# A joined first layer norm and modulation, nested branches for the extra expert blocks, and another layout of the down matrices

**Trace summary.** The page is one execution under the profiler, slowest core; times in us unless marked ns, Lnnn a source line. Parts: engine busy times, 40 slices in busy tenths (PEclk is TensorE's granted clock), DMA queues, the critical chain, the costliest instruction groups (busy, mean ns, idle before and its releaser), DMA issues.

```text
span 741.5 us, 10794 instructions
## 1 busy us (share of the span) xinstructions
PE 617.3 (83%) x4458; PEld 392.8 (53%) x4458; DVE 327.8 (44%) x592; ACT 135.0 (18%) x356; POOL 103.2 (14%) x144
## 2 busy tenths in 40 slices
PE   3679999899998798999754999888888878878494
PEld 2459999676765564454443655444444444435241
DVE  2463361655524552375675245433333333343248
ACT  1442351334343053011120100000000000000100
POOL 3000000100001202000012233322222222222100
PEclk9979999999998587999955899988999999989797
DMA  8981330003009798501499599999999999996243
GB/s 301 369 220 58 66 114 2 14 1 114 1 3 383 257 384 213 197 29 42 170 364 356 196 408 408 408 405 407 406 408 408 408 400 398 402 399 267 77 187 117
DMA packets 75899, 181.03 MB, mean 244 GB/s; under 512 B 22164, under 2 KB 26108, under 8 KB 75844
## 3 DMA queue, kind: packets, MB, share of 16 engines
q1 hardware_dynamic: 65220, 163.39, 59.5%
q0 software_dynamic: 7936, 14.09, 5.5%
q10 hardware_dynamic: 2688, 2.77, 1.1%
HBM read 176.25 MB, written 14.45 MB: 257 GB/s over the span
## 4 chain that ended last, share of the span: by engine, by line
PE 48%; SPq 25%; DVE 11%; DMA 8%; issue 4%; ACT 3%; DVEq 0%; ACTq 0%; POOLq 0%
SPq L431 24%; PE bank L941 9%; PE bank L1175 7%; PE bank L1279 6%; PE bank L1008 6%; PE bank L1297 3%; DMA ring<-in_moe_w_up_dram 3%; DMA ring<-in_ada_w_dram 2%; PE bank L895 2%; PE bank L990 2%; DMA x_tok<-in_x_sample_dram 2%; PE bank L1138 1%; PE bank L1061 1%; PE bank L1142 1%; PE bank L1032 1%
## 5 line engine op out<-in xcount | busy, mean ns | idle before, releaser
L1279 PE MATMUL bank<-late_w,xT 128*64 128x256 f32 x672 | 88.5, 423 | 19.8 <-DMA late_w<-in_moe_w_up_dram 15.9
L1279 PEld LDWEIGHTS bank<-late_w,xT 128*64 128x64 f32 x672 | 55.1, 152 | 59.3 <-DMA late_w<-in_moe_w_up_dram 26.5
L1279 PE MATMUL bank<-ring,xT 128*64 128x256 f32 x480 | 65.6, 435 | 16.9 <-DMA ring<-in_moe_w_up_dram 15.1
L1759 DVE COPY xT<-bank 128x512 f32<-128x512 f32 x36 | 24.7, 692 | 124.1 <-PE bank L1265 123.7
L1279 PEld LDWEIGHTS bank<-ring,xT 128*64 128x64 f32 x480 | 39.6, 157 | 47.2 <-DMA ring<-in_moe_w_up_dram 23.9
L838 ACT ACTIVATE sgl<-bank 128x128 f32<-128x128 f32 x36 | 10.0, 278 | 250.0 <-PE bank L1279 250.0
L601 POOL DMA_INDIRECT expert_rows<-ye,dsti x36 | 36.6, 1016 | 125.1 <-DVE ye L1778 125.1
L594 POOL DMA_INDIRECT xg<-h_scratch,srci x38 | 38.9, 1025 | 105.7 <-PE bank L1265 94.1
L1775 DVE SCALAR_TENSOR_TENSOR S<-bank,modrt,S 128x512 f32<-128x512 f32 x36 | 27.0, 751 | 37.3 <-PE bank L1297 37.3
L1297 PE MATMUL bank<-late_w,hT 128*64 128x512 f32 x168 | 40.7, 604 | 1.2 <-issue 1.2
L1008 PE MATMUL bank<-ring_r,h_high 128*128 128x512 f32 (+1 forms) x140 | 38.4, 415 | 0.0
(11 more groups left out here) (309 smaller groups left out, 883.3 us busy)
## 6 DMA issues: line engine op xcount, KB each, us to landing
ring<-in_ada_w_dram SPq DMA_DIRECT2D x22, 1024.0 KB, 10.3
late_w<-in_moe_w_gate_dram SPq DMA_DIRECT2D x21, 1024.0 KB, 16.5
late_w<-in_moe_w_up_dram SPq DMA_DIRECT2D x21, 1024.0 KB, 20.1
late_w<-in_moe_w_down_dram SPq DMA_DIRECT2D x21, 1024.0 KB, 19.9
ring<-in_moe_w_down_dram SPq DMA_DIRECT2D x15, 1024.0 KB, 20.1
ring<-in_moe_w_gate_dram SPq DMA_DIRECT2D x15, 1024.0 KB, 16.4
ring<-in_moe_w_up_dram SPq DMA_DIRECT2D x15, 1024.0 KB, 20.2
ring<-in_w_in_dram SPq DMA_DIRECT2D x7, 1024.0 KB, 6.0
```

What stands on the lines that cost most here:

```text
L1279: mm = pe.matmul(bank[2 + a][f * C:(f + 1) * C, 0:2 * P], x, w[:, kk, f, :, :], start=(kk == 0), stop=(kk == KD - 1))
```

**Starting point.**

| | us |
|---|---|
| median of 3 runs | 745.6 |
| lowest and highest of them | 738.8, 747.38 |
| the profiled execution | 743.77 |
| its span (first to last instruction) | 741.5 |
| PE busy | 617.3 (83%) |
| VectorE (DVE) busy | 327.8 (44%) |
| ScalarE (ACT) busy | 135.0 (18%) |
| mean DMA rate over the span | 257 GB/s |
| mean granted TensorE clock | 0.894 |

**Reference program.**

```python
x = layer_norm(DEEPNORM_ALPHA * x + gt1 * mix, ln1_g, ln1_b)      # (v - mean) * rstd * g + b
h2 = x * (1 + sc2) + sh2
x = layer_norm(DEEPNORM_ALPHA * x + gt2 * hier_moe(h2, ...), ln2_g, ln2_b)

# hier_moe: each row picks 1 of 4 groups and 2 of its 8 experts
hid = silu(t @ w_gate[e]) * (t @ w_up[e])      # w_gate, w_up: 1024 x 256
y  += combine[e] * (hid @ w_down[e])           # w_down: 256 x 1024
```

**Modification.**

- The scale and shift of the first layer norm and of the modulation that follows are joined once for the prompt rows and once for the sample rows (`joined`): scale' = (1 + sc2) * g, shift' = (1 + sc2) * b + sh2. A row tile's h2 comes from the normalised x with one multiplication and one addition. The x that the last sum needs is multiplied by g and increased by b afterwards; for the last two tiles this stands in later places of VectorE's order. ScalarE's scaling of x waits for it, and so does the load of expert 4 (before: for the last h2).
- The tests for extra pairs are nested: a pair's test is made only if the pair before was taken. Within them the transposes of the next pair's rows and their evacuations stand between the steps of the present pair, and those of the first extra pair stand ahead of the first test.
- The rows of a down matrix are spread over the partitions as `(p f)` in place of `(f p)`: each partition reads two neighbouring rows, 8 KB, in place of two separate 4 KB rows. So that the hidden columns match, the gate and up products read their moving operand's columns in steps of two.

```diff
--- before.py
+++ after.py
@@ -267,7 +267,7 @@
         s_fin = [sem(f"final_rows{j}") for j in range(NT)]
         f_v, f_l, f_o = sem("final_var"), sem("final_rstd"), sem("final_out")
         y_part = sem("ye_parts")
-        x_al, pe_sum = sem("x_scaled"), sem("sums_done")
+        x_al, pe_sum, x_norm = sem("x_scaled"), sem("sums_done"), sem("x_normed")
         hotw_ready, pe_wtb, wsl_ready = sem("weight_onehots"), sem("weight_table_done"), sem("slot_weights")
         s_out, s_kv = sem("outputs_stored"), sem("caches_stored")
         at_zero = sem("A_zeroed")
@@ -345,7 +345,7 @@
             w = w[e] if isinstance(e, int) else w[bass.ds(e, 1)].rearrange("o a b -> (o a) b")
             if r < 2:
                 return w.rearrange("(h p k) n -> p h k n", h=2, p=P)
-            return w.rearrange("(f p) n -> p f n", p=P)
+            return w.rearrange("(p f) n -> p f n", p=P)
 
         def slot_view(n, kd):
             return slot(n).rearrange("p (k n) -> p k n", k=kd)
@@ -445,7 +445,7 @@
                         sp.wait_ge(*freed([m for m in range(N0) if PLACE[m] == p][-1]))
                 elif e < R:
                     if r == 0:
-                        sp.wait_ge(*((pe_y, NT), (h2_ready, NP), (h2_ready, NT))[e - 2])
+                        sp.wait_ge(*((pe_y, NT), (h2_ready, NP), (x_norm, NT))[e - 2])
                 elif r < 2:
                     sp.wait_ge(pe_gu[k], n)
                 else:
@@ -454,8 +454,9 @@
 
             sp.wait_ge(ov_ready, 1)
             pairs = sp.value_load(ovi[0:1, 0:1], min_val=0, max_val=NOV // 2)
-            for i in range(NOV // 2):
-                with sp.If(pairs > i):
+            with ExitStack() as taken:
+                for i in range(NOV // 2):
+                    taken.enter_context(sp.If(pairs > i))
                     for b in (E + 2 * i, E + 2 * i + 1):
                         k = b % R
                         e = sp.value_load(ovi[0:1, b - E + 1:b - E + 2], min_val=0, max_val=E - 1)
@@ -613,8 +614,9 @@
                     gather(e + 2, e % 2)
                 if e >= 2:
                     scatter(e - 2, e % 2)
-            for i in range(NOV // 2):
-                with pool.If(pairs > i):
+            with ExitStack() as taken:
+                for i in range(NOV // 2):
+                    taken.enter_context(pool.If(pairs > i))
                     for b in (E + 2 * i, E + 2 * i + 1):
                         if b + 2 < NBLK:
                             pool.wait_ge(pe_xe, b + 1)
@@ -815,6 +817,7 @@
             def scale_x(j):
                 r = ROWS[j]
                 x = x_tok[0:r, j, :]
+                act.wait_ge(x_norm, j + 1)
                 act.activation(x, x, ACT.Copy, scale=ALPHA).then_inc(x_al, 1)
 
             evac_gt2(0)
@@ -823,7 +826,7 @@
                     evac_h2(j - 1)
                 if j < NT:
                     rstd(j)
-                if j >= 1:
+                if 1 <= j < NP:
                     scale_x(j - 1)
                 if j == NT:
                     evac_gt2(1)
@@ -831,6 +834,8 @@
             act.wait_ge(r_ex0, 1)
             link(act.activation(rt[:, 0, 0:NT * NG], rt[:, 0, 0:NT * NG], ACT.Exp))
             act.activation(rs[:, 5, :], rs[:, 5, :], ACT.Exp).then_inc(r_ex, 1)
+            scale_x(NP - 1)
+            scale_x(NP)
 
 
             def silu(a, w, used):
@@ -851,8 +856,9 @@
                     evac_hT((e - 1) % 2, e)
             act.wait_ge(ov_ready, 1)
             pairs = act.value_load(ovi[0:1, 0:1], min_val=0, max_val=NOV // 2)
-            for i in range(NOV // 2):
-                with act.If(pairs > i):
+            with ExitStack() as taken:
+                for i in range(NOV // 2):
+                    taken.enter_context(act.If(pairs > i))
                     for b in (E + 2 * i, E + 2 * i + 1):
                         silu(b % 2, None, (pe_gu[b % R], b // R + 1))
                     for b in (E + 2 * i, E + 2 * i + 1):
@@ -1271,7 +1277,7 @@
                 pe.wait_ge(xe_ev, rows)
                 if hid_free is not None:
                     pe.wait_ge(hid_done, hid_free)
-                w = wslot(k)[:, 0:2 * KD * UC].rearrange("p (g k f n) -> p k f g n", g=2, k=KD, f=2)
+                w = wslot(k)[:, 0:2 * KD * UC].rearrange("p (g k n f) -> p k f g n", g=2, k=KD, f=NF)
                 for kk in range(KD):
                     h = kk // 4
                     x = xT[:, a, kk % 4, h * C:(h + 1) * C]
@@ -1313,15 +1319,20 @@
                     down(b % 2, b % R, 16 * (b // R + 1), b + 1, b - 1 if b >= 2 else None)
             pe.wait_ge(ov_ready, 1)
             pairs = pe.value_load(ovi[0:1, 0:1], min_val=0, max_val=NOV // 2)
-            for i in range(NOV // 2):
-                with pe.If(pairs > i):
-                    for b in (E + 2 * i, E + 2 * i + 1):
-                        turn_x(b % 2, 16 * (b // 2 + 1), b - 1)
+            for b in (E, E + 1):
+                turn_x(b % 2, 16 * (b // 2 + 1), b - 1)
+            pe.wait_ge(xe_ev, E + 2)
+            with ExitStack() as taken:
+                for i in range(NOV // 2):
+                    taken.enter_context(pe.If(pairs > i))
                     for b in (E + 2 * i, E + 2 * i + 1):
                         gate_up(b % 2, b % R, 32 * (b // R + 1), b + 1, b - 1)
                     for b in (E + 2 * i, E + 2 * i + 1):
                         turn_h(b % 2, b + 1, b)
+                        if b + 2 < NBLK:
+                            turn_x(b % 2, 16 * ((b + 2) // 2 + 1), b + 1)
                         down(b % 2, b % R, 16 * (b // R + 1), b + 1, b - 1)
+                    pe.wait_ge(xe_ev, min(E + 2 * i + 4, NBLK))
 
 
             def sum_out(j):
@@ -1590,13 +1601,6 @@
                 link(dve.bn_stats(st[:, 6:12], x[:, 512:D]))
                 dve.bn_aggr(st[:, 12:14], st[:, 0:12]).then_inc(done, 1)
 
-            def ln_finish(x, j, rows):
-                r = ROWS[j]
-                st = stat[0:r, j % 2, :]
-                link(dve.reciprocal(st[:, 13:14], st[:, 13:14]))
-                link(dve.tensor_scalar(x, x, st[:, 12:13], st[:, 13:14], ALU.subtract, ALU.mult))
-                link(dve.tensor_tensor(x, x, rows[0:r, 0, :], ALU.mult))
-
             def logits(j):
                 r = ROWS[j]
                 dve.wait_ge(pe_rt, j + 1)
@@ -1606,8 +1610,6 @@
                 r = ROWS[j]
                 md = modP if j < NP else modS
                 x = x_tok[0:r, j, :]
-                if j == NP:
-                    dve.wait_ge(s_mods, 48)
                 dve.wait_ge(pe_y, j + 1)
                 if j < NP:
                     for half in range(2):
@@ -1622,26 +1624,49 @@
                 link(dve.scalar_tensor_tensor(x, x, ALPHA, ytmp[0:r, :], ALU.mult, ALU.add))
                 ln_stats(x, j, v_ready)
 
+            def joined(md, r):
+                link(dve.scalar_tensor_tensor(ytmp[0:r, :], md[2][0:r, :], 1.0, ln1[0:r, 1, :], ALU.add, ALU.mult))
+                link(dve.tensor_tensor(md[1][0:r, :], md[1][0:r, :], ytmp[0:r, :], ALU.add))
+                link(dve.scalar_tensor_tensor(md[2][0:r, :], md[2][0:r, :], 1.0, ln1[0:r, 0, :], ALU.add, ALU.mult))
+
             def modulated(j):
                 r = ROWS[j]
                 md = modP if j < NP else modS
                 x = x_tok[0:r, j, :]
-                dve.wait_ge(v_ln, j + 1)
+                st = stat[0:r, j % 2, :]
                 if j == 0:
                     dve.wait_ge(s_ln1, 32)
                     dve.wait_ge(s_modb, 32)
-                ln_finish(x, j, ln1)
-                link(dve.tensor_tensor(x, x, ln1[0:r, 1, :], ALU.add))
+                    joined(modP, P)
+                if j == 1:
+                    dve.wait_ge(s_mods, 48)
+                    joined(modS, LS)
+                dve.wait_ge(v_ln, j + 1)
+                link(dve.reciprocal(st[:, 13:14], st[:, 13:14]))
+                link(dve.tensor_scalar(x, x, st[:, 12:13], st[:, 13:14], ALU.subtract, ALU.mult))
                 if j >= 2:
                     dve.wait_ge(h2_st[j % 2], 16 * (j // 2))
                     dve.wait_ge(pe_ht, 2 * (j - 1))
-                link(dve.scalar_tensor_tensor(h2[0:r, j % 2, :], md[2][0:r, :], 1.0, x, ALU.add, ALU.mult))
+                link(dve.tensor_tensor(h2[0:r, j % 2, :], x, md[2][0:r, :], ALU.mult))
                 dve.tensor_tensor(h2[0:r, j % 2, :], h2[0:r, j % 2, :], md[1][0:r, :], ALU.add).then_inc(h2_ready, 1)
+                if j < NP - 1:
+                    x_scale(j)
+                    x_shift(j)
+
+            def x_scale(j):
+                x = x_tok[0:ROWS[j], j, :]
+                link(dve.tensor_tensor(x, x, ln1[0:ROWS[j], 0, :], ALU.mult))
+
+            def x_shift(j):
+                x = x_tok[0:ROWS[j], j, :]
+                dve.tensor_tensor(x, x, ln1[0:ROWS[j], 1, :], ALU.add).then_inc(x_norm, 1)
 
             for j in range(NT + 1):
                 if j < NT:
                     residual(j)
                     modulated(j)
+                else:
```

(16 more changed lines are left out.)

**Predicted.** The prediction took the blocks between 420 and 656 us to be bound by weight traffic at 406 GB/s. It summed 745.6 - 5.0 - 3 - 2.5 - 3.5 = 731.6, say 732.0 us, between 723.0 and 741.0.

**Effect.** The edit saved 1.2% of the run time.

| | before | after |
|---|---|---|
| median, us | 746.49 (4 runs, 738.8 to 747.49) | 734.54 (4 runs, 733.78 to 737.78) |
| the profiled execution, us | 743.77 | 733.78 |
| its span, us | 741.5 | 731.5 |
| mean granted TensorE clock | 0.894 | 0.912 |

The ratio of the runs is 0.9879, with a 95% interval of 0.9842 to 0.9916. Of 746.5 us that is 9.0 us less (6.3 to 11.8). The two medians lie 12.0 us apart, but the four times before spread over 8.7 us, and in the later comparisons the kernel before had medians of 743.43, 743.11 and 742.13 us (29, 15 and 15 runs); the text goes by the ratio.

The account below looks back on a forecast made before the run.

Parts of the forecast that it names:

- the layer norm's term: VectorE's path from last output projection to router: two 1.22 us operations fewer on each of the last two tiles, 5.0 us.
- expert 4's later load: Weight load ahead of the blocks: starts later, but queue time was empty before the first slot came free; counted as nothing.
- The down matrices' term: Down matrix loads: longer runs halve a fixed cost of some 11 ns per 161 ns packet, about 3 us.
- The extra pairs' term: Extra pairs: idle time ahead of a pair's products mostly hidden for the second, partly for the first; 2.5 us.
- The tail's term: Kernel's end: nested tests start first sums some 6 us sooner, only part counts because of row loads; 3.5 us.
- The strongest way to end slower: Gate and up products: columns in steps of two read slower; products 1.5 times as long end near 775 us; slower overall 0.06.

**Why the prediction was right on the whole, and where its terms were not.**

Forecast were 732.0 us, 723.0 to 741.0, from terms of 14.0 us in all, taken off 745.6 us. Measured were 734.54 us and 9.0 us less (6.3 to 11.8). The time came closer than the terms did, and that was luck: the 745.6 us that the sum started from were a high draw (742.13 to 743.43 us in three later series), and the layer norm's term, which by the ratio came out too small, made up for part of the others, which came out too large.

**The main cause is the layer norm.** With that part taken over alone the kernel gained 6.8 us (4.6 to 9.1) of the 9.0; the down matrices' layout alone gave 0.8 us and the nested and interleaved pairs alone 0.1 us, both not to be told from zero. The three alone make 7.7 us, within the interval of the whole. The main part of the mechanism was the one forecast: the experts' stretch is bound by weight transfers at 406 GB/s and starts when the first block's product frees a slot, so that time taken off VectorE's path to the router goes to the end.

**The layer norm's term (5.0 us forecast) left out a side effect that the prediction counted as nothing.** The two operations less on each of the last two tiles gave what was reckoned: with this part alone, 4.94 us from the fourth tile's start to the last logits (24.38 to 19.44), and 4.50 in the whole change, where VectorE waited 0.65 us for TensorE ahead of the last tile. But the prediction said of expert 4's later load that it changes nothing, since queue time stood empty before the first slot came free. That is right for its cost: issued 17 us later but still ahead of the gather, the load left the time where it was (ratio 1.0008, 0.9985 to 1.0032). It is wrong for the gather. In five traces in which this load was issued ahead of the first block's gather, the transpose came 6.69 to 7.72 us after the gather's issue (6.75 in the kernel before, with the DMA engines full: share 1.02, 401 GB/s). In the three in which it was issued behind the gather it came after 4.41 us (the whole change), 3.97 (the layer norm's part alone) and 3.44 (nothing changed but this load), and the last gave 1.9 us (0 to 3.7). In the trace with the layer norm's part alone the two effects add up to 7.7 us by the first product's start; with 6.8 us measured (4.6 to 9.1), the runs do not exclude the 5.0 us forecast. The Trainium skill, DMA: Bandwidth & Descriptors, section "Issuing engines are not separate DMA queues", says that transfers started by different engines end up on the same 16 DMA engines and interleave there; by that rule, the trace agrees: the load is issued by SyncE and the gather by GpSimd, and the gather's time halved with the DMA share down from 1.02 to 0.26.

**The down matrices' term (3 us) had about the right rate and an unproven size.** The prediction worked out a fixed cost of 11 ns on a packet of 161 ns from rates of 373 GB/s at 2 KB and 406 at 4 KB; those two rates give 14 ns, and with it the term would have been 4.1 us. The trace shows 406 to 410 GB/s in the full stretch, 1%. Timed alone it was 0.8 us less (2.7 less to 1.1 more), so 3 us was over the upper end. The Trainium skill, DMA: Bandwidth & Descriptors, section "Why small descriptors are slow (HBM only)", tells of a fixed overhead per packet inside the DMA engine; the direction agrees with the 1% here.

**The extra pairs' term (2.5 us) did not come.** The idle time ahead of a pair's products was to be hidden, mostly for the second pair and partly for the first. For the second it did vanish. For the first it grew, from 2.18 to 3.48 us with only the pairs and tests changed and to 3.42 us in the whole change: TensorE now waits ahead of the first test until VectorE has copied out the rows of both blocks, where it used to start once those of the first were there. And eight transposes (two blocks) are made for a third pair that these inputs do not have; their evacuations stand on VectorE ahead of the last pair's outputs, so that the last scatter comes 5.91 us after the start of the last down product in place of 4.91. From the first pair's transposes to the last scatter the two traces with interleaved pairs took 36.28 and 36.50 us, six with the pairs as they were 35.65 to 37.30. With only the pairs and tests changed, TensorE also waited 1.21 us for the last block's gate and up matrices; in the whole change it did not.

**The tail's term (3.5 us) was only partly there.** That TensorE starts the first sums sooner is right: its idle time went from 8.80 to 2.47 us. That only part of it counts, since the rows are loaded after the last scatter, is right too, and in its size: the second sums start 6.42 us after the issue of these loads in place of 10.29, 3.87 us less. What the prediction left out is TensorE's clock. In the changed kernel the granted clock from 696.84 to 710.0 us was 0.80 on the mean, between its levels of 1.2 and 2.4 GHz, in a stretch that follows a wait of 5.19 us for the rows; before it was 1.00 in the same work, and the 24 matmuls took 13.19 in place of 10.46 us. So of the 3.87 us, 1.15 reached the first statistics: from the issue of the row loads to them the trace has 14.0 us before and 12.85 after. With the nested tests alone the kernel was 1.2 us faster (3.3 faster to 0.9 slower); whether the tail as a whole gives 1 or 3 us in the median is open.

**The strongest way to end slower, columns read in steps of two at a lower rate, is there but small.** A product of 32 matmuls at full clock takes 3.84 us in place of 3.67, 5%, where 50% was the danger, and with this layout alone no loss showed in the time. The Trainium skill, SBUF — State Buffer, section "Door 1: The DMA port swizzle", says that SBUF has lines of 16 bytes and that accesses go at full bandwidth while at least two fall into a line; steps of 8 bytes are inside that. The trace agrees in the main, with the 5% beside it.

**What to carry to other kernels.**

This stage, bound by weight transfers, passed time on at its two ends only: look for the chain that starts such a stage and shorten that, and read a rate gain of 1% as 1% of that stage at most. Before calling a transfer free because its queue has spare time later, look at what small latency-bound transfer shares the DMA engines with it: moving 3 MB behind a gather was worth 1.9 us (0 to 3.7). Idle time of an engine ahead of work that also waits for a load is worth only what is left until that load lands, and the clock of the work behind may be lower than before, as it was here (0.80 against 1.00). Preparation for a next pair that stands ahead of the present pair's outputs delays the last of them, here by 1.0 us.

**What was not expected of the hardware.**

The gather of the first block took 3.44 us from issue to transpose with the DMA engines 26% busy, and 6.75 us with them at a share of 1.02; with 3 MB of weights issued 1.75 us behind it, it took 3.97 and 4.41 us at shares of 0.81 and 0.88. In the tail, the same 24 matmuls (128x512, float32) took 10.46, 10.57, 12.20 and 13.19 us in four traces, at granted clocks of 1.00, 1.00, 0.86 and 0.80, and what went ahead differed: 7.34 us of matmuls up to their start; a wait of 2.31 us behind 7.11 us of matmuls; a wait of 3.57 us; a wait of 5.19 us. Only these four executions show it, and that the wait is the cause was not tried by itself. The 12 matmuls ahead of them do not follow the length of the wait: they took 5.42 us behind waits of 1.75 and 2.47 us, 7.11 behind 2.28 and 7.34 behind 8.80.
